# Streaming encoder layer on eight cores: the routing query products in plain fp32, with a buffer for every query unit and gather slot

### What is the reference?

```python
def _peer(x, w_q, sub_keys, expert_u, expert_v):          # x = RMSNorm(h), D_MODEL = 1024
    ...
    q = (xb @ w_q).reshape(PEER_TOKEN_BLOCK, PEER_HEADS, 2, PEER_QDIM // 2)      # 8 heads, 256 columns each
    s = jnp.einsum('thpd,hpnd->thpn', q, sub_keys).astype(jnp.float32)            # 2 x 128 keys
    sv, si = lax.top_k(s, PEER_TOPK)                                              # 16
    cand = sv[..., 0, :, None] + sv[..., 1, None, :]
    ...
    top_s, top_pos = lax.top_k(cand..., PEER_TOPK)
    g = jax.nn.softmax(top_s, axis=-1)
    act = jax.nn.gelu(jnp.einsum('thkd,td->thk', expert_u[idx], xb), approximate=False)
    return jnp.einsum('thk,thkd->td', g * act, expert_v[idx])
# y = h + _peer(RMSNorm(h) * norm2_g)
```

### Which lines change?

The 8 query units are no longer split. TensorE multiplies them in plain fp32 from the raw buffer they land in, with the normed activations in plain fp32 too (`plain_job`). The first three of them use the three old raw buffers, the other five have buffers of their own, all loaded at the start of stage d behind the keys. The `w_hi`/`w_lo` pairs are given up before stage d, and all six gather slots have memory of their own, so that the gate on the fifth gather goes.

```diff
-N_RAW_D = 2
+N_PLAIN = PH - N_RAW
 SLOTS = 6
-LATE_SLOT = SLOTS - 2
@@ raw_buffers
-        n = u - FIRST_UNIT[3] - N_RAW - 1
-        if n < 0:
-            b = u % N_RAW
-        elif n < N_RAW_D:
-            b = N_RAW + n
-        else:
-            b = (u - N_RAW_D) % N_RAW
+        b = u % N_RAW if u < N_SPLIT + N_RAW else u - N_SPLIT
-POOL_UNITS = [UNITS.index(unit) for unit in (("wa", 1), ("wa", 3), ("wo", 2), ("pq", 2))]
+POOL_UNITS = [UNITS.index(unit) for unit in (("wa", 1), ("wa", 3), ("wo", 2))]
@@
+def plain_job(nc, pe, S, j, x):
+
+    start_job(pe, S, j)
+    buf, n_before, _ = RAW_OF[JOBS[j][0]]
+    if buf < N_RAW:
+        pe.wait_ge(S["w_in"][buf], 16 * (n_before + 1))
+    else:
+        pe.wait_ge(S["x_pq_in"][buf], 32)
+    w = S["w_raw"][buf].rearrange("p (k c) -> p k c", k=KT)
+    for k in range(KT):
+        ins = nc.tensor.matmul(job_bank(S, j)[0:OWN, 0, 0:UC], x[:, k, :], w[:, k, :], start=k == 0, stop=k == KT - 1)
     ins.then_inc(S["job_done"], 1)
@@ stage c
-        return [("split", u + 2)] * (u + 2 <= FIRST_UNIT[3]) + [("job", j) for j in JOBS_OF[u]]
+        return [("split", u + 2)] * (u + 2 < N_SPLIT) + [("job", j) for j in JOBS_OF[u]]
@@ stage d, sync
-            for n in range(N_RAW_D):
-                load_unit(sp, S, first + 1 + N_RAW + n)
-            walk({"lo": lambda h: load_unit(sp, S, first + h + 1 + N_RAW + N_RAW_D)})
+            for h in range(N_RAW, PH):
+                load_unit(sp, S, first + h)
@@ stage d, gpsimd
-            for u in [u for u in POOL_UNITS if u > first]:
-                split_lo(nc, pool, S, u, nc.gpsimd)
...
-                if e == LATE_SLOT:
-                    pool.wait_ge(S["x2_laid"], 2 * GROUPS)
@@ stage d, scalar
-                nc.scalar.activation(by_bank(W["xq_hi"], f), turned(aux[0], f), ACT.Copy).then_inc(S["x2_hi"], 1)
+                nc.scalar.activation(by_bank(W["xq"], f), turned(aux[0], f), ACT.Copy).then_inc(S["x2_hi"], 1)
...
-            def hi(h):
-                split_hi(nc, act, S, first + h + 1)
@@ stage d, vector
-            for f in range(2):
-                dve.wait_ge(S["x2_hi"], f + 1)
-                nc.vector.tensor_tensor(by_bank(W["xq_lo"], f), turned(aux[0], f), by_bank(W["xq_hi"], f).bitcast(F32),
-                                        ALU.subtract).then_inc(S["x2_split"], 1)
...
-            def lo(h):
-                if first + h + 1 not in POOL_UNITS:
-                    split_lo(nc, dve, S, first + h + 1)
@@ stage d, tensor
             def job(h):
-                own_tokens_job(nc, pe, S, job_of("pq", h), W["xq_hi"], W["xq_lo"], S["x2_split"] if h == 0 else None)
+                pe.wait_ge(S["x2_hi"], 2)
+                plain_job(nc, pe, S, job_of("pq", h), W["xq"])
```

More of the change, by code:

```diff
@@ L80 @@
 UNITS = [u for stage in STAGES for u in stage]
+N_SPLIT = len(UNITS) - PH
 FIRST_UNIT = np.cumsum([0] + [len(s) for s in STAGES]).tolist()
@@ L105, in raw_buffers @@
 def raw_buffers():
-    out, held = [], [[] for _ in range(N_RAW + N_RAW_D)]
+    out, held = [], [[] for _ in range(N_RAW + N_PLAIN)]
     for u in range(len(UNITS)):
-        n = u - FIRST_UNIT[3] - N_RAW - 1
-        if n < 0:
-            b = u % N_RAW
-        elif n < N_RAW_D:
-            b = N_RAW + n
-        else:
-            b = (u - N_RAW_D) % N_RAW
+        b = u % N_RAW if u < N_SPLIT + N_RAW else u - N_SPLIT
         out.append((b, len(held[b]), held[b][-1] if held[b] else None))
@@ L122 @@
 RAW_OF = raw_buffers()
-POOL_UNITS = [UNITS.index(unit) for unit in (("wa", 1), ("wa", 3), ("wo", 2), ("pq", 2))]
+POOL_UNITS = [UNITS.index(unit) for unit in (("wa", 1), ("wa", 3), ("wo", 2))]
 RESTS_AT = [("w_lo_pool", POOL_UNITS.index(u)) if u in POOL_UNITS else ("w_lo_done", u - sum(p < u for p in POOL_UNITS))
-            for u in range(len(UNITS))]
+            for u in range(N_SPLIT)]
 def job_of(kind, i, n=0):
@@ L198, in load_unit @@
         wait_rests(sp, S, before, 2)
-    sp.dma_start(S["w_raw"][buf], S["w_all"][:, u, :]).then_inc(S["w_in"][buf], 16)
+    landed = S["w_in"][buf] if buf < N_RAW else S["x_pq_in"][buf]
+    sp.dma_start(S["w_raw"][buf], S["w_all"][:, u, :]).then_inc(landed, 16)
 def split_hi(nc, act, S, u):
@@ L284, in own_tokens_job @@
                        k == 0, k == KT - 1)
+    ins.then_inc(S["job_done"], 1)
+def plain_job(nc, pe, S, j, x):
[8 more added lines that the diff above has]
+        ins = nc.tensor.matmul(job_bank(S, j)[0:OWN, 0, 0:UC], x[:, k, :], w[:, k, :], start=k == 0, stop=k == KT - 1)
     ins.then_inc(S["job_done"], 1)
@@ L398, in _ @@
             for k in range(KT):
-                sp.dma_start(kT[:, k, :], A["xT"][:, k * TOK:(k + 1) * TOK]).then_inc(S["x_in"][k], 16)
+                sp.dma_start(kT[:, k, :], A["xT"][:, k * TOK:(k + 1) * TOK]).then_inc(S["x_pq_in"][k], 16)
             load_unit(sp, S, 0)
@@ L452, in _ @@
             for k in range(KT):
-                act.wait_ge(S["x_in"][k], 16)
+                act.wait_ge(S["x_pq_in"][k], 16)
                 if k >= 4:
@@ L1419, in stage_d @@
     window = OWN - GROUP
-    order = [("hi", 0), ("lo", 0), ("job", 0), ("evac", 0), ("turn", 0), ("turned", 0), ("scores", 0), ("hi", 1), ("lo", 1),
+    order = [("job", 0), ("evac", 0), ("turn", 0), ("turned", 0), ("scores", 0),
              ("job", 1), ("evac", 1), ("turn", 1), ("turned", 1), ("lay_out", 0), ("lay_out", 1), ("first_8", 0), ("next_8", 0),
-             ("best_pairs", 0), ("lay_out", 2), ("find_keys", 0), ("lay_out", 3), ("tables", 0), ("hi", 2), ("lay_out", 4), ("scores", 1),
-             ("keep_tables", 0), ("lo", 2)]
+             ("best_pairs", 0), ("lay_out", 2), ("find_keys", 0), ("lay_out", 3), ("tables", 0), ("lay_out", 4), ("scores", 1),
+             ("keep_tables", 0)]
     order += [("lay_out", g) for g in range(5, GROUPS)]
     ahead = {0: [(0, "job", 2), (1, "evac", 2), (1, "turn", 2), (2, "turned", 2), (3, "job", 3), (4, "evac", 3), (4, "turn", 3),
-                 (5, "turned", 3), (6, "hi", 3), (6, "lo", 3), (7, "scores", 2), (8, "job", 4),
-                 (8, "hi", 4), (8, "lo", 4)],
+                 (5, "turned", 3), (7, "scores", 2), (8, "job", 4)],
              1: [(0, "evac", 4), (0, "turn", 4), (1, "turned", 4)]}
@@ L1435, in stage_d @@
         ahead.setdefault(h, [])
-        ahead[h] += [(2, "job", h + 4), (3, "evac", h + 4), (3, "turn", h + 4), (4, "turned", h + 4),
-                     (7, "scores", h + 2), (7, "hi", h + 4), (7, "lo", h + 4)]
-    last = {"hi": PH - 2, "lo": PH - 2}
+        ahead[h] += [(2, "job", h + 4), (3, "evac", h + 4), (3, "turn", h + 4), (4, "turned", h + 4), (7, "scores", h + 2)]
     for h in range(PH):
@@ L1443, in stage_d @@
                 order.append((ROUTING[g], h + 1))
-            order += [(step, n) for at, step, n in ahead[h] if at == g and n <= last.get(step, PH - 1)]
+            order += [(step, n) for at, step, n in ahead[h] if at == g and n < PH]
     order.append(("item", items))
@@ L1544, in item @@
                                      scale=W["gelu"][:, e % NW:e % NW + 1]).then_inc(S["e_gated"], 1)
-            walk({"hi": hi, "evac": evac, "turned": keep_turned, "scores": scores, "lay_out": lay_out, "find_keys": weigh_picks,
+            walk({"evac": evac, "turned": keep_turned, "scores": scores, "lay_out": lay_out, "find_keys": weigh_picks,
                   "item": item})
@@ L1677, in item @@
                                                    accum_out=W["dot"][:, e % NW:e % NW + 1]).then_inc(S["e_dot"], 1)
-            walk({"lo": lo, "first_8": first_8, "next_8": next_8, "best_pairs": best_pairs,
+            walk({"first_8": first_8, "next_8": next_8, "best_pairs": best_pairs,
                   "find_keys": find_keys, "tables": tables, "keep_tables": keep_tables, "item": item})
@@ L1711, in lay_out @@
             def lay_out(g):
-                pe.wait_ge(S["x2_split"], 3)
+                pe.wait_ge(S["x2_hi"], 2)
+                pe.wait_ge(S["x2_split"], 1)
                 pe.wait_ge(S["x2_place"], 1)
@@ L1755 @@
 e_gated e_y y_done cb_n2_in state_keys_in rows_out""".split()
-SEM_LISTS = {"x_split": 2, "w_in": N_RAW + N_RAW_D, "evac": 2, "x_in": KT, "e_in": SLOTS, "s_out": GH, "k_rot": 2, "k_by": BATCH}
+SEM_LISTS = {"x_split": 2, "w_in": N_RAW, "evac": 2, "x_pq_in": KT, "e_in": SLOTS, "s_out": GH, "k_rot": 2, "k_by": BATCH}
 def build(nc, A):
@@ L1781, in build @@
             S["w_raw"] = [S["w_all_raw"][:, b, :] for b in range(N_RAW)]
-            for i in range(2):
-                split_pair(weights, i)
             with ExitStack() as mixers:
+                for i in range(2):
+                    split_pair(mixers, i)
                 make(mixers, S, "mix", kT=([KT, TOK], F32), qbd=([NH, OWN_P], F32), qsd=([NH * (P + 16)], F32),
@@ L1824, in build @@
             W = {}
-            make(weights, W, "d", xq_hi=([KT, OWN], F32R), xq_lo=([KT, OWN], F32R), place=([GROUPS, P], F32R), xl=([GROUPS, D], F32),
```

(5 more changed lines are left out.)

### What does the profiler show before the change?

One profiled execution on the slowest core, in us unless ns is written; L12 is line 12 of the kernel. 1 busy time (PEld: TensorE's weight loads), 2 busy tenths in 40 slices (PEclk: granted clock), 3 DMA queues, 4 the chain that ended last, 5 costly groups with the idle time before them and its releaser, 6 DMA issues. The chain is left out here.

```text
span 670.6 us, 8667 instructions; the slowest of 8 cores (665.1 to 670.6 us)
## 1 busy us (share of the span) xinstructions
PE 543.2 (81%) x3226; PEld 403.8 (60%) x3226; DVE 393.3 (59%) x793; ACT 273.2 (41%) x509; POOL 134.3 (20%) x117
## 2 busy tenths in 40 slices
PE   6299939999879999986899875897979775676864
PEld 4288939998879989685789875553524321121211
DVE  0850966468742222255767775666977859577543
ACT  3444542447233211164669645755433323131311
POOL 2220000011200000006000540523335242433320
PEclk9677978999969999997799898769989899989799
DMA  8630134445651322147655759599999999999993
GB/s 253 222 93 34 65 94 142 157 127 179 184 175 64 125 81 79 64 126 273 221 201 208 280 209 307 221 309 344 339 332 345 335 337 340 338 337 336 328 342 142
DMA packets 24663, 145.64 MB, mean 217 GB/s; under 512 B 4396, under 2 KB 4940, under 8 KB 8108
## 3 DMA queue, kind: packets, MB, share of 16 engines
q0 software_dynamic: 11424, 78.18, 34.9%
q1 hardware_dynamic: 13196, 66.89, 29.4%
HBM read 141.52 MB, written 1.44 MB: 213 GB/s over the span
## 5 line engine op out<-in xcount | busy, mean ns | idle before, releaser
L1742 PE MATMUL bank<-d_uv,d_act 128*72 128x512 f32 x288 | 145.7, 642 | 43.4 <-ACT d_act L1543 43.2
L223 DVE TENSOR_TENSOR w_lo<-all_w_all_raw,w_hi 128x1024 fp32r<-128x1024 f32 x94 | 120.1, 1324 | 90.9 <-ACT w_hi L212 90.8
L1675 DVE SCALAR_TENSOR_TENSOR d_uv<-d_uv,d_xl 128x1024 f32<-128x1024 f32 x72 | 87.5, 1219 | 61.1 <-DMA d_uv<-in_uv,d_expert 60.9
L1742 PEld LDWEIGHTS bank<-d_uv,d_act 128*72 128x72 f32 x288 | 39.8, 152 | 130.0 <-ACT d_act L1543 72.6
L1478 POOL DMA_INDIRECT d_uv<-in_uv,d_expert x72 | 81.2, 1127 | 142.9 <-PE bank L1742 100.4
L212 ACT ACTIVATE w_hi<-all_w_all_raw 128x1024 fp32r<-128x1024 f32 x102 | 101.4, 1048 | 18.8 <-DMA all_w_all_raw<-in_w_all 12.9
L254 PE MATMUL bank<-gla_x_hi,w_hi 128*128 128x256 f32 x208 | 64.4, 310 | 24.3 <-DVE gla_x_lo L615 11.4
L254 PE MATMUL bank<-w_hi,gla_x_hi 128*128 128x256 f32 x256 | 74.3, 290 | 3.1 <-ACT mix_v_area L968 3.1
L256 PE MATMUL bank<-w_hi,gla_x_lo 128*128 128x256 f32 x256 | 73.4, 287 | 0.0
L255 PE MATMUL bank<-w_lo,gla_x_hi 128*128 128x256 f32 x256 | 73.3, 287 | 0.0
L1533 ACT ACTIVATE d_gelu<-d_dot 128x1 f32<-128x1 f32 x72 | 14.6, 203 | 139.9 <-DVE d_uv L1675 139.6
(11 more groups left out here) (287 smaller groups left out, 911.2 us busy)
## 6 DMA issues: line engine op xcount, KB each, us to landing
all_w_all_raw<-in_w_all SPq DMA_DIRECT2D x51, 1024.0 KB, 6.4
mix_kT<-in_xT SPq DMA_DIRECT2D x8, 256.0 KB, 7.7
all_scratch<-mix_kT SPq DMA_DIRECT2D x32, 64.0 KB, 2.7
all_scratch<-k_scales POOLq DMA_DIRECT2D x16, 128.0 KB, 6.0
d_w_raw_d<-in_w_all SPq DMA_DIRECT2D x2, 1024.0 KB, 13.4
a_const_a<-in_const_a SPq DMA_DIRECT2D x1, 1369.5 KB, 16.8
d_uv<-in_uv,d_expert POOLq DMA_INDIRECT x72
c_ck<-in_ckT SPq DMA_DIRECT2D x1, 1024.0 KB, 9.4
```

The lines of the kernel that those rows point to most:

```text
L223: engine.tensor_tensor(S["w_lo"][slot][:, c], S["w_raw"][buf][:, c], S["w_hi"][slot][:, c].bitcast(F32), ALU.subtract).then_inc(S[RESTS_AT ...
L1675: nc.vector.scalar_tensor_tensor(out=W["uv"][:, e % SLOTS, 0:D], in0=W["uv"][:, e % SLOTS, 0:D], scalar=1.0, in1=W["xl"][:, g, :], op0=ALU ...
L1742: ins = nc.tensor.matmul(y_bank[rows, f, :], at, W["uv"][:, e % SLOTS, D + f * 512:D + (f + 1) * 512], start=e == 0, stop=e == items - 1)
```

### How fast was the old version?

| what | value |
|---|---|
| median of 3 runs | 673.86 us (672.85 to 685.14) |
| profiled execution, its own time | 672.49 us |
| span of its slowest core | 670.6 us (the cores: 665.1 to 670.6) |
| PE busy | 543.2 us, 81% |
| DVE busy | 393.3 us, 59% |
| ACT busy | 273.2 us, 41% |
| POOL busy | 134.3 us, 20% |
| DMA moved | 145.64 MB, of it 78.18 MB in the queue of the gathers |

### What happened to the run time?

New time over old: 0.9954, so close to no change.

The changed kernel takes 670.28 us (median of 13 runs), the kernel before 673.86 us; the ratio of the times is 0.9954, 95% interval 0.9938 to 0.9971. Ratios and mean spans are taken from the fast runs alone: in the slow ones, whatever the kernel, the cores of a die show a lower granted clock and take longer. The profiled execution took 669.34 us, its slowest core again core 4.

What follows compares the result with a forecast made beforehand. The prediction took DMA to bound the last stage, so only the gathers' start could move: 0.6 + 0.5 + up to 1, minus 1.1, plus little smoothing later, called about 2 us gained, giving 671.5 us, range 666 to 677.

Steps and rivals of the forecast that it cites:

- Less work in the gathers' stretch is worth nothing: Last stage, 450 to 655 us, DMA-bound: taking splits from VectorE and ScalarE shortens nothing there.
- Own slots for all gathers are worth nothing: Last stage: the late gate on gathers 4 and 5 left no DMA idle, as four were queued; own slots shorten nothing.
- The price of the plain product: Query products on TensorE: 3.9 us for eight plain fp32 against 2.8 split; head 1's takes 1.1 us more.
- The scores would start 0.5 us earlier: Head 0's scores product: one weight unit fewer ahead of keys and iota in the queue, start some 0.5 us earlier.
- Leaving out the first query unit's split is worth 0.6 us: End of the stage before: without this 2.36 us VectorE split, its last evacuation is not held up; about 0.6 us gained.
- "Up to 1" for waiting behind conversions: Ahead of the first gathers: less waiting behind conversions, up to 1 us gained.
- smoothing later: Last term of the sum, no place in the kernel given: a little gain, no size given.
- The kernel ends when the first gathers start plus that transfer: Last stage: the 72 gathers bring the same bytes as before, so only their start can move the end.

### Why was the prediction right, and which of its steps were not?

Forecast were 671.5 us, within 666 to 677, and no change over 2%; measured were 670.28 us and a ratio of 0.9954 (0.9938 to 0.9971), a gain of 3.1 us where about 2 was expected.

**The main cause.** The kernel gains because two splits on VectorE no longer stand in the way of the first gathered item. Stage d starts that item 3.0 us sooner (mean of eight cores, 436.1 to 433.1 us); from there to the last item it takes 222.35 us instead of 222.6, as DMA was and is busy for 0.99 of it. Of the 3.0 us, 0.5 lies ahead of stage c (the stage before PEER, which is stage d), where nothing was changed, 1.3 in stage c and 1.2 in stage d. In stage c the last evacuation stood behind the first query unit's split on VectorE and began 1.05 us after its product's end on every core; now it begins after 0.04 us. In stage d 0.9 us is the first gather: its issue on GpSimd took 1.89 us beside VectorE's split of a later query unit, and takes 1.03 without it, on every core. What lies between nearly cancels: head 0's plain product takes 1.1 us more and the scores' wait for the keys 1.2 us less, the way from there to head 1's query rows 0.6 us less, and the lay-outs behind it (TensorE products that bring the normed rows into the order of the items) 0.6 us more. The check: with plain products kept, but every split, the gate on the gathers and the load order as they had been, the mean of the eight spans was 666.3 us, the same as before the change (666.2) and above the changed kernel's 664.4 on that chip. Since several things were put back together there, the shares of each rest on the traces; the share of the one split in stage c was not resolved by its own timed run (0.9964 of the time before, interval 0.9922 to 1.0006).

**Less work in the gathers' stretch is worth nothing: right.** VectorE's work between 450 and 655 us fell from 144 to 137 us and ScalarE's from 65 to 58, and the DMA rate stayed at 337 to 338 GB/s.

**Own slots for all gathers are worth nothing: right as far as the runs can tell.** With the fifth gather held back again until the lay-outs are done, GpSimd stood for 6.2 us and the mean span was 664.7 against 664.4 us (standard error of the difference 0.6); the DMA engines were idle for 9.7 us from 412 to 646 us, against 10.1 with the gate gone, so the four gathers already queued kept them busy.

**The price of the plain product: right for head 0, not for head 1.** The prediction took 3.9 us for a head's product against 2.8, and gave 1.1 us back through head 1. Head 0's product took 5.38 us instead of 4.2 on the slowest core (granted clock 0.69 from 412 to 416 us), and its evacuation came 1.1 us later after stage c, mean of eight cores. Head 1's took 3.47 us at full clock, 0.7 more than before on that core and not 1.1; and in the mean of eight cores the way from head 0's scores to head 1's evacuation went from 4.7 to 4.1 us, since five cores of the kernel before ran it at a granted clock of 0.51 to 0.69, and all cores of the changed one at full clock. Why the clock was lower there before is not shown. What the prediction gave back in head 1's product was given back in the lay-outs behind it, which took 0.6 us more at a lower granted clock (on the slowest core 0.59 instead of 0.85 from 424 to 428 us). That the total came out near the forecast is luck. That these two products are on the path is shown: with half of both left out the kernel fell to 0.989 of the time before (0.9845 to 0.9936).

**The scores would start 0.5 us earlier: right on the slowest core** (417.71 to 417.27 us), 0.1 in the mean of eight cores, counted from the last evacuation of stage c. The keys landed 6.6 us after their issue instead of 9.5, close to the 3 us of the forecast, and then the longer product, not the keys, was what the scores waited for.

**Leaving out the first query unit's split is worth 0.6 us: too small.** It is 1.0 us, the 1.05 that the last evacuation waited less the 0.04 it still waits. With that split put back alone the 1.05 us were back on every core.

**"Up to 1" for waiting behind conversions: right in size, without its mechanism.** It is the 0.9 us of the first gather's issue, and the prediction did not see that VectorE's split holds up GpSimd. With the seven splits of stage d done again, into buffers that nobody reads, the issue took 1.89 us again, the first item came 1.0 us later and the ratio to the kernel before was 1.004 (1.0001 to 1.0079). In the other direction GpSimd's split holds up VectorE: head 0's top 16 was 0.4 us longer on seven cores of the kernel before, and 2.7 us on the eighth. But on the seven VectorE waited for ScalarE's exponential afterwards, and with the splits done again the exponential came no later (22.7 us after stage c in both). It cost time on one core alone, where VectorE ended last.

**The sum does not reach the forecast.** The terms 0.6 + 0.5 + 1 - 1.1 add up to 1.0 us; the rest of "about 2" was called smoothing later, and no row stood behind it. Through the items 0.25 us was gained. With the evacuation at 1.0 and the rest as measured, the change accounts for 2.2 to 2.5 us ahead of the first item, so part of the forecast's closeness is luck.

**"The kernel ends when the first gathers start plus that transfer": right for this change only.** When head 0's tables were put ahead of two lay-outs, the first item came 2.2 us earlier and the mean span was 665.8 us instead of 664.4. The six slots were full, and the seventh gather waited 15.8 us for the first item's products on TensorE, where it had waited 10.6, with the DMA share at 0.30 from 448 to 452 us. There are two limits at the head of the stage: when the first gather goes out, and when TensorE has done the lay-outs, a query product and the first item so that slots come free. Leaving out half a product moved the first item 2.6 us and the seventh gather 3.3 us forward, counted from stage c, and paid in full; moving the tables brought the first item 2.2 us forward and put the seventh gather 1.8 us back.

### What carries over to other kernels?

In a stage that is bound by DMA, work off the other engines is worth only what it takes from the path to the first transfer, or from the wait at which the queue runs dry; read those two gaps and leave the averages. A step that gets faster pays only if nothing else was waited for at its end: here a shorter top 16 only waited longer for the exponential. Before moving a start forward, look at what frees the first buffer: an earlier start with the same first release only moves the gap. And where VectorE and GpSimd both have work, read the durations of the small instructions between the large ones, not only the gaps.

### What did the runs show of the hardware?

VectorE and GpSimd held each other up, at single instructions and not throughout. The kernel before on core 4, GpSimd's timeline and then VectorE's:

```profile
419.80 4.98 POOL L223 TENSOR_TENSOR w_lo<-all_w_all_raw,w_hi 128x1024 fp32r<-128x1024 f32 x2 [19.28 <-ACT w_hi L212]
```

```profile
421.62 0.60 DVE L1601 CAST d_sif<-d_si 72x32 f32<-72x32 uint32 x1
...
430.51 2.35 DVE L223 TENSOR_TENSOR w_lo<-all_w_all_raw,w_hi 128x1024 fp32r<-128x1024 f32 x2
```

The same CAST in the changed kernel:

```profile
421.15 0.18 DVE L1591 CAST d_sif<-d_si 72x32 f32<-72x32 uint32 x1
```

MAX8, FIND_INDEX8 and MATCH_REPLACE8 ran beside GpSimd's split at the durations that they have without it (0.27 to 0.28 us on 72x128 elements). The CAST waited: it ended at 422.22 us, when GpSimd's first half did (422.18). Which of the two waits is a matter of nanoseconds. VectorE's next instruction, an addition of 72x256 elements with two inputs in SBUF, began within 0.012 us of the second half of GpSimd's split on every core. On seven cores it took its usual 0.41 us, and GpSimd's half took 2.65 us instead of 2.38. On core 7 it took 2.67 us, and GpSimd's half 2.40:

```profile
415.66 2.67 DVE L1604 TENSOR_TENSOR d_cand<-d_sv 72x256 f32<-72x256 f32 x1
```

The first gather's issue took 1.89 us on each of the eight cores in each of the three kernels with splits in stage d, and 1.03 us on each core in the seven other profiles. With the seven splits done again into buffers that nobody reads, on core 4, the split beside it began at 428.32 us, its first half took 1.22 us to 429.54, and the gather's issue ran from 428.55 to 430.44 us, to 0.9 us after that end. The second half, from 429.45 us on, took its usual 1.22 us beside the rest of the issue. The Trainium skill, page "SBUF — State Buffer", section "SBUF: two separate sides", calls the port pair that the two engines share "an exclusive lock, not a bandwidth split": whichever starts first has it for the whole instruction, a GpSimd operation or a VectorE operation in a two-port mode or, against a GpSimd operation that reads SBUF, with two SBUF inputs. The additions above agree, as one of the two engines took its usual time and the other waited (2.67 against 0.41 us on VectorE, 2.65 against 2.38 on GpSimd), and so do 1.89 against 1.03 us for the gather's issue, if it counts as an operation that reads SBUF; that the second half of the split ran on beside it says that only a part of the issue needs the pair. The CAST has one input; whether it ran in a two-port mode no trace here shows.

A 256-column fp32 product of 128 rows took 0.43 us in a row of eight (3.47 us) at full clock, against 0.35 us for the three fp32r products that it replaces (2.8 us for 24): the plain form is a quarter dearer on TensorE. When TensorE is not the bound, that can be the cheaper side, since the three-product form also asks for one pass of ScalarE (1.99 us) and one of VectorE (2.35 us) or GpSimd (4.98 us) over each unit.
